# Taking the last eight units of the down projection tile by tile, with four of them split into another region of SBUF

## The diff under test

Eight units, not four, are taken tile by tile at the end. Eight must then be split at the same time: the first four of them go to `w_down`, a view of `mid_r` over the region of `x1t`, once the last up unit has been read; the last four go to the usual slots, each once the unit eight before it has been read.

```diff
+DOWN_LAST = 8
...
         hid = cut(big_r, 0, 2, FC, M)
+        w_down = cut(mid_r, 0, DOWN_LAST - SLOTS, 2, D)
...
                 return w_late[:, n - U_OUT - SLOTS, 0, :], w_late[:, n - U_OUT - SLOTS, 1, :]
+            if NUNIT - DOWN_LAST <= n < NUNIT - SLOTS:
+                return w_down[:, n - NUNIT + DOWN_LAST, 0, :], w_down[:, n - NUNIT + DOWN_LAST, 1, :]
             slot = (n - NPAIR) % SLOTS
...
                 prior = n - SLOTS if n < U_OUT + SLOTS or n >= U_UP + SLOTS else n - KC
+                if NUNIT - DOWN_LAST <= n < NUNIT - SLOTS:
+                    prior = U_DOWN - 1
+                elif n >= NUNIT - SLOTS:
+                    prior = n - DOWN_LAST
                 need(act, w_used, prior - NPAIR + 1)
...
-            for fc in range(FC - SLOTS):
+            for fc in range(FC - DOWN_LAST):
                 pe.wait_ge(hid_lo, fc + 1)
...
             pe.wait_ge(hid_lo, FC)
             for t in range(NTILE):
                 for half in range(2):
-                    for fc in range(FC - SLOTS, FC):
+                    for fc in range(FC - DOWN_LAST, FC):
                         down(t, half, fc)
```

## The program it belongs to

```python
def conv_gated_mlp(x, w_up, conv_w, conv_b, w_down):
    h = x @ w_up                                   # 1024 -> 2 x 2816
    ...                                            # 3 taps along the tokens
    a, gate = jnp.split(h, 2, axis=-1)
    return (jax.nn.silu(gate) * a) @ w_down        # 2816 -> 1024

f = conv_gated_mlp(x, w_up[l], conv_w[l], conv_b[l], w_down[l])
x = layer_norm(DEEPNORM_ALPHA * x + f, ln2_g[l], ln2_b[l])
```

## Baseline

| what | before |
|---|---|
| median of three executions | 717.33 us |
| the profiled execution | 703.45 us |
| its span, slowest core | 701.4 us |
| spans of the eight cores | 696.9 to 701.4 us |
| TensorE matmul busy | 661.8 us (94%) |
| VectorE, ScalarE, GpSimd busy | 358.5, 334.0, 351.7 us |
| mean granted TensorE clock | 0.989 to 0.991 |

### Its profile

The page is one execution under the profiler, slowest core; times in us unless marked ns, Lnnn a source line. Parts: engine busy times, 40 slices in busy tenths (PEclk is TensorE's granted clock), DMA queues, the critical chain, the costliest instruction groups (busy, mean ns, idle before and its releaser), DMA issues.

```text
span 701.4 us, 9887 instructions; the slowest of 8 cores (696.9 to 701.4 us)
## 1 busy us (share of the span) xinstructions
PE 661.8 (94%) x3906; PEld 566.0 (81%) x3906; DVE 358.5 (51%) x573; ACT 334.0 (48%) x595; POOL 351.7 (50%) x163
## 2 busy tenths in 40 slices
PE   2999999999999999998889996999999999999995
PEld 2778877898879998775666776999999999877763
DVE  4778995797139000017872255666666666200017
ACT  3667768643274433247773422554554554522210
POOL 1357598858242643200008050677677777655540
PEclk9999999999999999999999997999999999999998
DMA  8943200526312223307424305334434434443302
GB/s 222 271 142 81 80 1 2 171 92 175 117 61 91 90 75 107 102 1 232 143 74 151 111 30 148 121 122 142 155 125 141 157 123 140 136 144 121 120 31 80
DMA packets 25262, 81.11 MB, mean 116 GB/s; under 512 B 3469, under 2 KB 4190, under 8 KB 25218
## 3 DMA queue, kind: packets, MB, share of 16 engines
q1 hardware_dynamic: 24886, 80.21, 37.2%
q10 hardware_dynamic: 332, 0.29, 0.2%
HBM read 76.27 MB, written 2.81 MB: 113 GB/s over the span
## 4 chain that ended last, share of the span: by engine, by line
PE 84%; DVE 5%; ACT 4%; issue 3%; DMA 2%; POOLq 0%; POOL 0%; SPq 0%; DVEq 0%; ACTq 0%
PE ps L110 25%; PE ps L112 24%; PE ps L111 24%; PE ps L1416 2%; ACT big L876 2%; DVE stats L987 1%; PE ps L1425 1%; PE ps L1426 1%; PE ps L1757 1%; PE ps L1450 1%; ACT big L885 1%; DMA big<-in_x_remote 1%; PE ps L1762 1%; DMA kx_area<-in_bias 1%; PE ps L1687 1%
## 5 line engine op out<-in xcount | busy, mean ns | idle before, releaser
L433 POOL TENSOR_TENSOR w_split<-w_raw,w_split 128x1024 fp32r<-128x1024 f32 x94 | 230.9, 2461 | 216.9 <-ACT w_split L426 216.9
L426 ACT ACTIVATE w_split<-w_raw 128x1024 fp32r<-128x1024 f32 x94 | 99.1, 1054 | 98.1 <-PE ps L112 95.1
L110 PE MATMUL ps<-mid_r,w_split 128*128 128x344 f32 x352 | 113.7, 323 | 2.8 <-DVE mid_r L1367 2.8
L111 PE MATMUL ps<-mid_r,w_split 128*128 128x344 f32 x352 | 113.3, 322 | 0.0
L112 PE MATMUL ps<-mid_r,w_split 128*128 128x344 f32 x352 | 113.1, 321 | 0.0
L110 PE MATMUL ps<-w_split,big_r 128*128 128x512 f32 (+2 forms) x260 | 103.8, 399 | 2.1 <-POOL w_split L433 1.6
L112 PE MATMUL ps<-w_split,big_r 128*128 128x512 f32 (+2 forms) x260 | 102.4, 394 | 0.0
L111 PE MATMUL ps<-w_split,big_r 128*128 128x512 f32 (+2 forms) x260 | 102.2, 393 | 0.0
L110 PEld LDWEIGHTS ps<-mid_r,w_split 128*128 128x128 f32 x352 | 67.0, 190 | 3.1 <-DVE mid_r L1367 3.1
L111 PEld LDWEIGHTS ps<-mid_r,w_split 128*128 128x128 f32 x352 | 67.0, 190 | 0.0
L112 PEld LDWEIGHTS ps<-mid_r,w_split 128*128 128x128 f32 x352 | 67.0, 190 | 0.0
(11 more groups left out here) (213 smaller groups left out, 1301.3 us busy)
## 6 DMA issues: line engine op xcount, KB each, us to landing
w_raw<-in_w_units SPq DMA_DIRECT2D x100, 512.0 KB, 3.9
big<-in_x_remote SPq DMA_DIRECT2D x9, 448.0 KB
kx_area<-in_bias SPq DMA_DIRECT2D x12, 304.0 KB, 3.7
qk_area<-in_bias SPq DMA_DIRECT2D x12, 304.0 KB, 3.3
w_split_x<-in_x_window SPq DMA_DIRECT2D x6, 512.0 KB, 14.9
vg_area<-in_x_remote SPq DMA_DIRECT2D x6, 448.0 KB
qk_area<-vg_area SPq DMA_DIRECT2D x4, 344.0 KB, 5.2
gains<-in_ln_g SPq DMA_DIRECT2D x2, 512.0 KB, 6.2
```

The source lines that it names most:

```text
L110: pe.matmul(out, lh, rh, start=first, stop=False)
L111: pe.matmul(out, lh, rl, start=False, stop=False)
L426: act.activation(w_of(n)[0], raw_of(n), ACT.Copy).then_inc(w_hi, 1)
L433: pool.tensor_tensor(lo, raw_of(n), hi.bitcast(F32), ALU.subtract).then_inc(w_lo, 1)
```

## Expected

TensorE, busy throughout at the full granted clock, was taken as the limit. +0.3 - 0.6 = -0.3 us against 703.45 us gave 703.2 us for the profiled execution; median 700 to 719 us, within 2% at 0.94.

## Timing with the edit

New time over old: 1.0023, so close to no change.

Over 20 executions of each kernel the median went from 704.14 us to 705.88 us. Executions in which two neighbouring cores ran at a lower granted clock and took some 15 us longer (in one execution of before, 62 us) occur with either kernel; they are left out of the comparison (the single median of 717.33 us that stood ahead was such an execution). Without them the ratio is 1.0023, 95% interval 1.0014 to 1.0032: the changed kernel is 1.6 us slower (0.0023 x 704).

The account below looks back on a forecast made before the run.

Parts of the forecast that it names:

- +0.3 us at TensorE: Ahead of the last unit: TensorE's wait for GpSimd was to grow by 0.3 us, from 1.56 to about 1.9 us.
- -0.6 us at VectorE: After the last matmul: VectorE, free in time for the last half tile, was to give back 0.6 us.
- a wait of about 1.9 us: Tile-by-tile part: TensorE reaches the last unit at 662.6 us, but GpSimd has it ready only near 664.5 us.
- The prediction's way to slower: Burst of loads and splits at 3.0 us a unit: last unit ready at 668.9 us, kernel about 707.5 us.
- the pacing by slots: GpSimd's splits: one unit in 4.17 us, waiting for TensorE to free slots; with the free region, 2.40 us a unit.

## Review

### Why the prediction was wrong

**The direction.** Forecast was a gain of 0.3 us, too small to be seen, from +0.3 us at TensorE and -0.6 us at VectorE. Measured: 1.6 us slower, ratio 1.0023 (1.0014 to 1.0032). The median of 705.88 us lies within the 700 to 719 us that were given, but these were that wide for executions with a lower granted clock, so this says nothing for the mechanism. The main cause is the fall of TensorE's granted clock behind the waits for the last units, 1.6 us on the cores where it happens (95.9 against 94.3 us between first and last down matmul, in the kernel before with only its wait prolonged, to 2.65 us); longer waits add to it. With the same matmuls in the same order, and the four units of the free region loaded and split earlier, the waits and the fall are gone and the kernel takes 702.33 us against 704.19 us, ratio 0.9973.

**The step that was missing: the clock.** The prediction took every matmul at 0.232 us, since the clock stood at full through the wait of 1.56 us in the kernel before. It gave a fall of the clock neither a term nor a chance. Five of eight cores of the changed kernel fell to 1.2 GHz after waits of 1.6 to 2.4 us, which nearly doubles the distance of some eight matmuls (0.43 us, not 0.23).

**The step that was mis-sized: the wait.** The prediction had GpSimd end the last of eight units 8 x 2.45 = 19.6 us after the last one that it splits at TensorE's pace, and a wait of about 1.9 us, 0.3 us more than before. On the slowest core it was 20.6 us, for loads took 4.3 us there in place of the 3.3 us that the sum used: three raw buffers hold load, rounding and subtraction of a unit, and 4.3 + 1.06 + 2.40 us for three units leaves about 2.6 us a unit, slower than GpSimd alone. TensorE waited 2.4 us in two pieces. On core 7, where loads took 3.3 us, the wait was 1.0 us, less than forecast. That slow loads make the longer waits is read from these traces; no run changed the loads' duration alone. The prediction's way to slower (3.0 us a unit, a long wait) went in this direction but overdid the pace (measured 20.6 / 8 = 2.6 us) and lacked the clock; that its 707.5 us lie near the 706.25 us of the profiled execution is luck.

**The step that held: VectorE.** It was said that VectorE would be free for the last half tile and give back 0.6 us. From the last matmul's start to VectorE's end it is 4.85 us after and 5.45 us before, on all eight cores.

**The sum on the slowest core.** With no wait at all, first to last down matmul take 91.44 us (measured with the free region used and only four units by tile). Before they take 93.28 us, after 95.99 us: 1.84 us lost to the wait then, 4.55 us now. The starts of matmuls around the two waits give 0.86 and 1.91 us (1.09 and 2.14 less 0.23), the fall 1.6, together 4.4 us. Less 0.6 us at VectorE, the core ends 101.9 + 2.7 - 0.6 = 104.0 us after its first down matmul; measured 103.9.

**What was right and unused.** The prediction saw that the free region ends the pacing by slots. That was worth 1.8 us of the time from the first down matmul to the end by itself, as the kernel with the region and with four units by tile, as before, shows (701.66 us against 704.19 us, ratio 0.9964); the change spent this, and more, by asking for the last unit 7 x 0.695 = 4.9 us into the tile-by-tile part. With four units by tile it is asked for 4 x 4.17 + 3 x 0.695 = 18.8 us after the same point. Six units by tile, with a wait of 0.22 us, keep nearly all of it (702.57 us, ratio 0.998). The intervals of the three faster kernels (region alone, six units, eight units split early) overlap; from the first down matmul to the end they take 100.1, 100.0 and 99.5 us, and only this tells them apart.

### What to carry to other kernels

Before work is put into an order that asks for several inputs in quick succession, compare the time at which the producer has the last one with the time at which it is asked for, with loads at their loaded duration and every buffer of the chain counted; extra space helps only if it is filled early. A wait of TensorE as long as those here (1.6 to 2.65 us) should be priced with and without a fall of its clock, and the fall added to the high end: one fall cost 1.6 us here. In a program on many cores the slowest one counts, so a cost that strikes five cores of eight can be paid in full.

### What was unexpected of the hardware

- The clock's fall is not decided by the wait's length alone: after one wait of 1.6 us it fell on core 4 and held on core 6 of one execution, and it held on all eight cores behind the 1.6 us of the kernel before; behind 2.65 us it fell on five of eight. With the wait of 2.65 us it set in between the end of the wait and 1.6 us after it. What else decides was not isolated.
- A fall slows some eight matmuls (666.27 to 669.42 on the slowest core) and costs 1.6 us.
- Loads of 512 KB, one every 4.2 us in the kernel before, took 3.2 to 3.6 us (medians of the cores). When eight units followed each other without waiting for a slot, the median was 4.1 to 4.3 us on five cores of the changed kernel and 3.3 to 3.5 us on the other three; with the region alone it was 4.1 to 4.5 us on five and 3.2 to 3.4 us on three. Why some cores were spared was not tried.
